# Input projection's feature sum in rounds, with five modulation blocks loaded outside the ring, and a reordered second attention

## The edit

The first four modulation blocks are cut anew: block j now holds the scale and the shift of the features 256 j to 256 j + 255. Blocks 0, 1, 2, 3 and 6 leave the ring; they are loaded to a memory area of their own (`early`; block 6 into the place of block 3). The first three input blocks come in rounds: quarter j of `in1`, `in0` and `in2`, for j from 0 to 3, right after modulation block j, and are multiplied in that order, into six banks. The scaled and shifted features are written back to PSUM and no longer to `Z`. VectorE sums block 6 after the queries' and keys' norm and no longer before it. In the second block ScalarE writes the compressed keys and values twice when it evicts them and makes the second copy of the normed keys, two parts of `ro` have another length, the first two attention logits go ahead of the compressed values, and several counters of finished banks become one.

```diff
+HEAD = ("in1", "in0", "in2")
+EARLY = (0, 1, 2, 3, 6)
-    order = [f"ada{j}" for j in range(4)]
-    for name in [f"in{i}" for i in range(Z1B)] + ["up_pool", ...]:
+    order = list(HEAD)
+    for name in [f"in{i}" for i in range(len(HEAD), Z1B)] + ["up_pool", ...]:
 def quarter_no(name, q):
+    if name in HEAD:
+        return len(HEAD) * q + HEAD.index(name)
...
+        early = region[:, NK * S - 16 * QUARTER:].rearrange("p (b n) -> p b n", n=QUARTER)
...
# SyncE
+            def load(b):
+                if b >= RING:
+                    sp_.wait_ge(left[b % RING], b // RING)
+                sp_.dma_start(ring[:, b % RING, :], quarter_ap(b)).then_inc(loaded[b % RING], 16)
+            for n, j in enumerate(EARLY):
+                if j >= 4:
+                    sp_.wait_ge(sem("ada_summed"), 4)
+                for q in range(QUARTERS):
+                    if n:
+                        sp_.wait_ge(early_loaded[q], 16 * n)
+                    sp_.dma_start(early[:, QUARTERS * min(j, 3) + q, :],
+                                  a["early"][QUARTERS * n + q]).then_inc(early_loaded[q], 16)
+                for b in ((0, 1, 2), (3, 4, 5), (6, 7, 8), range(9, 4 * RING), ())[n]:
+                    load(b)
...
# TensorE
-            norm_transposes("n1", XN1)
-            for j in range(4):
-                wait_used(pe, f"ada{j}")
+            turn_pair(0)
+            for j in range(QUARTERS):
+                pe.wait_ge(sem("ada_added"), j + 1)
                 ada(j)
...
-            for i in range(3):
-                z1(i)
+                for name in HEAD:
+                    z1(int(name[2:]), (j,))
+                if j + 1 < QUARTERS:
+                    turn_pair(j + 1)
+            z1(3, (0, 1))
...
# ScalarE
-            ahead("in0", 0, 1)
-            split_high("n1")
+            for j in range(KC // 2):
+                ahead(HEAD[0], j, 0)
+                act.wait_ge(sem("norm_shifted"), nth_norm("n1", KC // 2, j + 1))
+                act.activation(hTh[:, 2 * j:2 * j + 2, :], PS[:, 3, :].rearrange("p (c s) -> p c s", c=2),
+                               ACT.Copy).then_inc(sem("norm_high"), 1)
+                ahead(HEAD[2], j, 0)
...
# VectorE
             ada(0)
-            for j in range(1, 4):
-                ada(j)
-            dve.wait_ge(sem("ada_summed"), 4)
...
-            split_low("n1", lambda c: adaT[:, 8 + c:9 + c], lambda c: adaT[:, c:c + 1])
-            ada(6)
+            for j in range(KC // 2):
+                four, pair = slice(4 * j, 4 * j + 4), slice(2 * j, 2 * j + 2)
+                dve.wait_ge(sem("ada_summed"), j + 1)
+                link(dve.tensor_tensor(adaT[:, four], PS[:, 2, four], cols[:, b0 + 4 * j:b0 + 4 * j + 4], ALU.add))
+                link(dve.scalar_tensor_tensor(adaT[:, 4 * j:4 * j + 2], adaT[:, 4 * j:4 * j + 2], 1.0,
+                                              cols[:, g0 + 2 * j:g0 + 2 * j + 2], ALU.add, ALU.mult))
+                dve.wait_ge(sem("turned"), turned_by("n1", j + 1))
+                for i in range(2):
+                    ins = dve.tensor_scalar(PS[:, 3, i * S:(i + 1) * S], PS[:, 3, i * S:(i + 1) * S],
+                                            adaT[:, 4 * j + i:4 * j + i + 1], adaT[:, 4 * j + 2 + i:4 * j + 3 + i],
+                                            ALU.mult, ALU.add)
+                ins.then_inc(sem("norm_shifted"), 1)
+                if j + 1 < KC // 2:
+                    ada(j + 1, [0])
+                dve.wait_ge(sem("norm_high"), nth_norm("n1", KC // 2, j + 1))
+                dve.tensor_tensor(hTl[:, pair, :], PS[:, 3, :].rearrange("p (c s) -> p c s", c=2),
+                                  hTh[:, pair, :].bitcast(F32), ALU.subtract).then_inc(sem("norm_split"), 1)
+                if j + 1 < KC // 2:
+                    ada(j + 1, [1, 2, 3])
...
             normed1_heads(slice(0, 9), 3, [(0, 0, 0, H1, 1), (512, K1, H1, 1, 2)], "qk1_normed")
+            ada(6)
...
# second block, TensorE
-            transposes("c2", N2, "n2_filled", 2)
+            transposes("c2", XN2, "z2_kept", 2 * 3)
...
-            transposes("k2", N2, "n2_filled", 3)
+            transposes("k2", N2, "k2_doubled", 2 * T)
...
-            RO_PARTS = (range(0, 3), range(3, 6), range(6, 9), range(9, RT_N))
+            RO_PARTS = (range(0, 3), range(3, 6), range(6, 7), range(7, RT_N))
...
             transposes("pz", PZ, "cmp_probs", 1)
-            pe.wait_ge(sem("turned_kept"), kept_by("pz", KC))
-            pe.wait_ge(sem("rec_gated"), 4)
-            cmp_values(0)
             attention("a2")
...
                 for u in range(n + 3):
+                    if tag == "a2" and u < 2:
+                        kept = (("turned_kept", kept_by("pz", KC // 2)), ("pz_kept_high", KC // 2))[u]
+                        pe.wait_ge(sem(kept[0]), kept[1])
                     if u < n:
                         logits(u)
+                    if tag == "a2" and u == 1:
+                        pe.wait_ge(sem("rec_gated"), 4)
+                        cmp_values(0)
```

More of the change, by code:

```diff
@@ L85 @@
 NCOL = _at
-PAIRED = {"in1": "ada6", "in6": "ada7", "up_pool": "ada8", "out0": "ada5", "out1": "ada10",
+HEAD = ("in1", "in0", "in2")
+EARLY = (0, 1, 2, 3, 6)
+PAIRED = {"in6": "ada7", "up_pool": "ada8", "out0": "ada5", "out1": "ada10",
           "pq1": "ada11"}
 def plan():
-    order = [f"ada{j}" for j in range(4)]
-    for name in [f"in{i}" for i in range(Z1B)] + ["up_pool", "ada9", "ada4", "up_attn", "out0", "out1", "pq0", "pq1"]:
+    order = list(HEAD)
+    for name in [f"in{i}" for i in range(len(HEAD), Z1B)] + ["up_pool", "ada9", "ada4", "up_attn", "out0", "out1", "pq0", "pq1"]:
         order += [name] + [PAIRED[n] for n in [name] if n in PAIRED]
@@ L312, in build_program @@
         multiplied = [sem(f"quarter_multiplied{i}") for i in range(RING)]
+        early_loaded = [sem(f"early_loaded{i}") for i in range(QUARTERS)]
         def wait_loaded(eng, name, q):
@@ L368, in nth_norm, with nth_bank, in_bank @@
             return each * NORMS.index(tag) + n
-        normed1 = Z[:, 0, 0:KC * S].rearrange("p (c s) -> p c s", c=KC)
+        BANKS_DONE = {"up": 0, "out1": 3, "ao1": 4, "oo1": 5, "dn5": 6}
+        def nth_bank(name, n):
+            return BANKS_DONE[name] + n
+        def in_bank(i, t):
+            return t if i == 2 else 4 + (2 * i + t) % 4
         def x_bank(i):
@@ L454, in _ @@
             sp_.dma_start(ones[:, :], a["consts"][:, 2 * P:3 * P]).then_inc(small, 16)
-            for b in range(RING):
-                sp_.dma_start(ring[:, b, :], quarter_ap(b)).then_inc(loaded[b], 16)
+            def load(b):
[12 more added lines that the diff above has]
+                    load(b)
             n = N_QUARTERS // RING
-            with sp_.Fori(1, n) as r:
+            with sp_.Fori(4, n) as r:
                 for i in range(RING):
@@ L512, in ada @@
                     for q in range(4):
-                        last = pe.matmul(PS[:, 7, 4 * j + q:4 * j + q + 1], src[:, q * P:(q + 1) * P], ones[:, 0:1],
+                        last = pe.matmul(PS[:, 2 if j < 4 else 7, 4 * j + q:4 * j + q + 1], src[:, q * P:(q + 1) * P], ones[:, 0:1],
                                          start=True, stop=True)
@@ L523, in token_major @@
             def token_major(name, src, bank, per=2, rows=P, first=True, last=True, inner=NB, c0=0, norm=None,
-                            bank_done=None, quarters=range(QUARTERS), mixed=False):
+                            bank_done=False, quarters=range(QUARTERS), mixed=False):
                 for h in quarters[:-2] if bank_done else quarters:
@@ L558, in token_major @@
                     if (t, o) != outs[-1]:
-                        ins.then_inc(sem(bank_done), 1)
+                        ins.then_inc(sem("bank_done"), 1)
             def feature_major(name, q, width, place, norm=None):
@@ L638, in _, with turn_pair, z1 @@
             pe.wait_ge(sem("small_loaded"), SMALL_ALL)
-            norm_transposes("n1", XN1)
-            for j in range(4):
-                wait_used(pe, f"ada{j}")
-                ada(j)
[L644 to L647, removed]
-            for i in range(3):
-                z1(i)
+            for row in ("norm_scaled_first", "norm_scaled_second"):
+                pe.wait_ge(sem(row), nth_norm("n1", 2, 1))
+            def turn_pair(j):
+                if j == 2:
+                    for row in ("norm_scaled_first", "norm_scaled_second"):
+                        pe.wait_ge(sem(row), nth_norm("n1", 2, 2))
+                if j:
+                    pe.wait_ge(sem("norm_split"), nth_norm("n1", KC // 2, j))
+                for c in (2 * j, 2 * j + 1):
+                    for t in range(T):
+                        last = pe.transpose(PS[:, 3, (c % 2) * S + t * P:(c % 2) * S + (t + 1) * P],
+                                            XN1[:, t, c * P:(c + 1) * P], ident[:, :])
+                last.then_inc(sem("turned"), 1)
+            def z1(i, quarters=range(QUARTERS)):
```

(112 more changed lines are left out.)

19 lines of the change are left out of this document (7 added, 12 removed).

## The computation

```python
ada = c @ w_ada + b_ada                       # 1024 -> 6 * 1024
shift1, scale1, gate1, shift2, scale2, gate2 = split(ada, 6)
h = rms_norm(x, g_norm1) * (1 + scale1) + shift1
z = h @ w_in                                  # 1024 -> 3524: q, k, v, iq, ik, iw, pool, gates
...                                           # top-k attention, pooling, w_out, expert layer
proj = rms_norm(x, norm1_g) @ w_in_2          # second block: rx, rgate, q, kc, vc, ks, vs, kw, vw, ...
y_rnn = (rg_lru(rx) * gelu(rgate)) @ w_rnn_out
k_cmp, v_cmp = compress(kc), compress(vc)     # 15 compressed keys of each of 4 groups
o = g0 * attn(q, k_cmp, v_cmp) + g1 * attn(q, ks, vs) + g2 * attn(q, kw, vw)
```

## The kernel as it stood

| | before |
|---|---|
| median of three runs | 1653.56 us (1649.99 to 1655.81) |
| the profiled execution's own time, beside its span | 1656.26 us, 1654.4 us |
| TensorE busy, mean granted clock | 1556.4 us (94%), 0.977 |
| VectorE, ScalarE, GpSimd busy | 1101.6, 840.4, 1103.9 us |
| 16 DMA engines: moved, mean rate | 280.07 MB, 169 GB/s |
| TensorE busy, 0 to 40 us in tens | 0.00, 4.64, 2.73, 2.70 us |
| TensorE busy, 40 to 80 us in tens | 5.58, 10.00, 8.31, 8.22 us |
| DMA share, 20 to 80 us in tens | 0.91, 0.89, 0.56, 0.53, 0.63, 0.81 |

### Its profile

The page is one execution under the profiler, slowest core; times in us unless marked ns, Lnnn a source line. Parts: engine busy times, 40 slices in busy tenths (PEclk is TensorE's granted clock), DMA queues, the critical chain, the costliest instruction groups (busy, mean ns, idle before and its releaser), DMA issues. The chain is left out here.

```text
span 1654.4 us, 27016 instructions
## 1 busy us (share of the span) xinstructions
PE 1556.4 (94%) x9679; PEld 1359.3 (82%) x9679; DVE 1101.6 (67%) x1666; ACT 840.4 (51%) x1437; POOL 1103.9 (67%) x453
## 2 busy tenths in 40 slices
PE   2898898999999999999999999999999988999999
PEld 2685537999999999988888888888888756799987
DVE  5563645999937777768888888761756275368850
ACT  1454215555566666655445554547764354554443
POOL 0771006889986666658888888855985621688896
PEclk9999789999999999999999999999999889999999
DMA  7665355455454444435555555545554510455554
GB/s 278 207 230 203 127 181 201 165 178 178 153 190 141 140 141 141 141 127 190 190 194 193 196 190 191 198 141 176 192 192 140 166 52 26 153 179 182 187 179 140
DMA packets 77397, 280.07 MB, mean 169 GB/s; under 512 B 8577, under 2 KB 9089, under 8 KB 77186
## 3 DMA queue, kind: packets, MB, share of 16 engines
q1 hardware_dynamic: 76592, 276.68, 49.3%
q10 hardware_dynamic: 722, 2.27, 0.4%
HBM read 277.86 MB, written 1.05 MB: 169 GB/s over the span
## 5 line engine op out<-in xcount | busy, mean ns | idle before, releaser
L2071 POOL TENSOR_TENSOR low<-ring,high 128x1024 fp32r<-128x1024 f32 x449 | 1103.7, 2470 | 539.9 <-ACT high L977 539.3
L977 ACT ACTIVATE high<-ring 128x1024 fp32r<-128x1024 f32 x449 | 472.8, 1058 | 438.1 <-PE PS L346 381.7
L344 PE MATMUL PS<-hTh,high 128*128 128x256 f32 (+1 forms) x1648 | 472.7, 287 | 9.7 <-POOL low L2071 7.5
L346 PE MATMUL PS<-hTh,low 128*128 128x256 f32 (+1 forms) x1648 | 467.9, 284 | 0.0
L345 PE MATMUL PS<-hTl,high 128*128 128x256 f32 (+1 forms) x1648 | 467.8, 284 | 0.0
L344 PE MATMUL PS<-high,hTh 128*128 128x512 f32 x940 | 370.6, 394 | 14.4 <-POOL low L2071 5.9
L345 PE MATMUL PS<-low,hTh 128*128 128x512 f32 x940 | 367.9, 391 | 0.0
L346 PE MATMUL PS<-high,hTl 128*128 128x512 f32 x940 | 367.8, 391 | 0.0
L1801 DVE TENSOR_TENSOR hTl<-region,hTh 128x256 fp32r<-128x256 f32 x128 | 289.2, 2261 | 57.9 <-ACT hTh L1231 57.9
L344 PEld LDWEIGHTS PS<-hTh,high 128*128 128x128 f32 (+1 forms) x1648 | 316.3, 192 | 13.0 <-POOL low L2071 9.2
L345 PEld LDWEIGHTS PS<-hTl,high 128*128 128x128 f32 (+1 forms) x1648 | 316.2, 192 | 0.0
(11 more groups left out here) (283 smaller groups left out, 1535.1 us busy)
## 6 DMA issues: line engine op xcount, KB each, us to landing
ring<-in_stream SPq DMA_DIRECT2D x523, 512.0 KB, 3.3
X<-in_x SPq DMA_DIRECT2D x1, 1024.0 KB, 5.1
region<-in_band ACTq DMA_DIRECT2D x1, 1024.0 KB
result<-X SPq DMA_DIRECT2D x4, 256.0 KB, 2.0
region<-in_skeys ACTq DMA_DIRECT2D x1, 512.0 KB
region<-in_consts ACTq DMA_DIRECT2D x1, 352.0 KB, 3.4
region<-in_wpool ACTq DMA_DIRECT2D x1, 256.0 KB
cols<-in_cols SPq DMA_DIRECT2D x1, 208.0 KB, 5.1
```

Source lines behind the costliest of these rows:

```text
L344: pe.matmul(out_, sh, mh, start=start, stop=False, **kw)
L346: return pe.matmul(out_, sl, mh, start=False, stop=stop, **kw)
L977: act.activation(high[:, b % RING, :], ring[:, b % RING, :], ACT.Copy).then_inc(rounded[b % RING], 1)
L2071: pool.tensor_tensor(low[:, b % RING, :], ring[:, b % RING, :], high[:, b % RING, :].bitcast(F32), ALU.subtract).then_inc(left[b % RING], 1)
```

## Measured

Change in run time: +0.84%.

The changed kernel took 1666.66 us (median of four runs, 1662.36 to 1670.72); the kernel before, run beside it, took 1651.78 us (1649.09 to 1655.81). The ratio is 1.0084 with a 95% interval of 1.0059 to 1.0108: slower by 0.84% (14.9 us between the two medians), and outside the forecast range of 1641 to 1659 us.

The account below looks back on a forecast made before the run. Until the third input block is multiplied, a chain through the modulation blocks was taken to set the time. Savings of 1.5 + 3 + 1.5 = 6 us, less 2 for block 6, gave 1649.5 us, range 1641 to 1659.

Parts of the forecast that it names:

- The head in rounds: Front, to the third input block: four rounds of at least 15.4 us, some 17 if stretched; 1.5 us saved.
- The term that failed: Ahead of the index scores: 2 us dropped from the 6 us gain for a late block-6 sum on VectorE.
- The counter-case: Rounds and scores: GpSimd stretches VectorE's steps over 2.4 us, TensorE waits some 12 us more, 1659 us; slower had 0.22.
- The second block: Second block: hidden 3.0 us wait plus earlier attention logits, entered in the sum as 3 + 1.5 us saved.
- 3.0 us wait: Second block, turning of the compressed logits' probabilities: two more output quarters ahead of it hide the wait, 3 us saved.
- earlier logits: Second block: first attention logits no longer stand behind the compressed values, estimated at another 1 to 2 us.
- key copies: Second block: copies taken off VectorE end on no long wait; no gain entered in the sum.

Follow-up runs that it names:

- second part alone: Kernel before with only the second block's reordered ro parts, ScalarE doubled copies and earlier logits, front untouched: 1643.19 us, ratio 0.9946.
- four kernels with separate blocks: Changed kernel (1666.66 us), and it with block 6 behind block 7 (1648.11), only past the scores (1656.53), or GpSimd's splits cut short (1650.47).

## Looking back

### Why the prediction was wrong

The main cause: block 6's modulation sum was put on VectorE between the keys' norm and the index scores, in a stretch where GpSimd splits weights without a pause. Its eight steps took 13.9 us instead of 6, the norm ahead of them 9.28 us instead of 2.66, and TensorE's pooling product waited 14.3 us for the scores, where the kernel before has no such wait. With that one call moved behind block 7's sum the kernel took 1648.11 us instead of 1666.66: 18.6 us (19 us by their ratios to the kernel before, 0.9968 and 1.0084). With GpSimd's splits there cut to 8 of 1024 columns and the order untouched, one run took 1650.47 us and the wait was gone.

- **The head in rounds: right in its total, partly by luck in its parts.** The forecast was rounds of at least 15.4 us, 17 where GpSimd stretches VectorE, an end of the third input block between 80 and 85 us instead of 84.40, and 1.5 us saved. The rounds took 15.1 to 16.0 us, and the block was evicted at 82.47 us, 1.9 us earlier. VectorE's six sum steps took 10.7 us of each of the first three rounds, 11 having been forecast. But the 36 products took 9.9 to 11.1 us of TensorE, not 8.2: 7 to 14 of them in each round were issued 0.43 us apart, the rest 0.23. Turning, sums and waiting took 4.3 to 5.2 us, not 7.2. The long sum steps were just covered because the products ran slowly: in the first round the steps ended at 36.5 us and the products, begun at 26.06 us, at 37.3 us; in 8.2 us they would have ended at 34.3 us, by estimate. VectorE's timeline of the changed kernel, 8 to 92 us, shows a round's shift, sum and the next shifts:

```profile
25.83 10.70 DVE L1634 SCALAR_TENSOR_TENSOR region<-region,cols 128x512 f32<-128x512 f32 x6
...
38.98 1.00 DVE L1662 TENSOR_SCALAR PS<-PS,adaT 128x256 f32<-128x256 f32 x2
...
54.07 1.00 DVE L1662 TENSOR_SCALAR PS<-PS,adaT 128x256 f32<-128x256 f32 x2
...
69.91 1.00 DVE L1662 TENSOR_SCALAR PS<-PS,adaT 128x256 f32<-128x256 f32 x2
```

- **The term that failed:** "of which I drop 2 for a late block-6 sum on VectorE in front of the index scores". With the sum moved the kernel was 18.6 us faster, and that is what this term measured. The stretching by GpSimd was read from the trace before (four steps in 7.22 us), applied to the rounds, and left out here, although in the kernel before GpSimd was busy 18.06 us of 80 to 100 us and 13.49 us of the next 20 us. Two sums were missing. One is the norm: it took 6.6 us more, which alone does no harm, since with block 6 moved it stayed at 9.26 us and TensorE waited 0.4 us. The other is VectorE's deadline: it had idled only 5.2 us before the scores at 99.18 us, and the pooling product of the changed kernel could have started at 107.2 us. 104.1 us for the end of the norm, 13.9 for block 6 and 3.5 for the scores is 121.5 us, 14 late. With the sum moved only past the scores, that wait fell to 0.4 us but the kernel still took 1656.53 us: the modulation sum behind it came late, and a product of the seventh input block, whose quarters share the ring with it, waited 8.5 us.
- **The counter-case came closest.** It had GpSimd stretch VectorE's steps to over 2.4 us in every round and ahead of the scores, some 12 us more waiting and 1659 us. In the rounds the stretching was covered, ahead of the scores it was not: 14.3 us there alone.
- **The second block: right in sign, too small.** Forecast were 4.5 us, from a 3.0 us wait and 1 to 2 us of earlier logits, with the key copies ending on no long wait. That part alone was worth 9.2 us. The wait fell from 3.0 to 0.4 us, but the key copies did end on one: eight steps took 19.98 us beside GpSimd's splits and held TensorE for 2.4 us; four of them on ScalarE left 9.87 us and no wait. The earlier logits showed no gain (78.3 and 78.0 us for the stretch behind them). The larger part was the compressed logits: with two quarters of `ro` moved behind them they came 6.0 us earlier on this path, not 3. The 3.0 us wait understated the room beside the softmax, because the products ahead of it ran slowly: two quarters took 8.4 us there (granted clock 0.75 from 1316 to 1327 us), and four took 11.2 us with the part alone (granted clock 1.00).
- **What stays open.** With block 6 moved the whole change still takes 4.9 us more than its second part alone (1648.11 and 1643.19 us; the intervals of their ratios to the kernel before, 0.9944 to 0.9991 and 0.9927 to 0.9966, overlap). Up to the expert layer's first query (the peer query) the front is not seen to lose it: that is copied at 258.13 us in the one and 257.38 us in the other. Right behind it the traces do differ: from there to the first activation of the expert layer it is 35.4 us in the kernel before and 34.4 us with the second part alone, but 37.4 to 40.4 us in the four kernels with separate blocks. In the first 20 us of this stretch the DMA engines moved 226 GB/s with block 6 moved and 262 with the second part alone; in the next 20 us TensorE's granted clock was 0.74 in the one and 1.00 in the other. Why the quarters come more slowly there was not tried. In the traces of the kernels with separate blocks the main queue's packets fill 53.0 to 53.5% of the span for the same 276.68 MB, against 49.3 and 49.8% without them; whether that costs time was not tried.

On the stretched steps the Trainium skill ("SBUF — State Buffer", section "Who interferes with whom") says that a VectorE instruction with two inputs in SBUF (the on-chip memory), or in one of its two-port modes, contends with a GpSimd instruction that reads SBUF for a shared pair of ports, and that this pair is locked for one of them, not shared. The traces agree: a 0.75 us step took 2.73 us beside splits of 2.4 to 2.6 us, and 0.75 us without them.

### What to carry to other kernels

A piece of work moved to another place of an engine must be priced at the rate of that place, with what its neighbour does there, and set against every deadline behind it: a sum of 6 us, priced at 2 us in front of the scores, took 14 us there, where VectorE had 5 us of idle time. A stretching that was seen in one place of the trace belongs in every sum where the same two engines are busy. And a gain at one end can hide a loss at the other: parts of a bundled change are better judged one by one (here -9.2 us for the second block, +18.6 us for the place of block 6, and +4.9 us with wide bounds for the rest).

### What the runs showed that was not expected

Not every VectorE step is stretched beside GpSimd's splits. With block 6 moved, the scores ran from 103.62 us inside a row of splits that lasted from 93.15 to 112.96 us, and kept their 0.34 to 0.5 us a step: one of their inputs is in PSUM, TensorE's output memory. The selection's steps (0.29 us before, at 102.7 to 108 us beside GpSimd's splits) kept theirs too, while a `tensor_scalar` from SBUF to SBUF with one tensor input took 2.62 us instead of 0.48 us.

TensorE's clock was also lower behind the long wait. In the changed kernel the granted clock was 0.77 in the 20 us with most of the wait and 0.81 in the next 20 us, and 1.00 in both before. 1.00 is the upper of its two levels, 2.4 GHz, throughout; in the lower windows part of the time was spent at 1.2 GHz (windows of the changed kernel; busy time of the engines, clock, share of the DMA engines, GB/s):

```profile
100.00:120.00 20.00, 7.24 (x32) 5.65 (x31) 19.61 (x16) 4.95 (x6) 14.37 (x6) 0.77 0.59 182
120.00:140.00 20.00, 18.41 (x69) 15.13 (x70) 18.55 (x59) 3.78 (x5) 4.67 (x2) 0.81 0.16 52
```

The pooling product behind the wait, in TensorE's timeline of the changed kernel:

```profile
121.59 6.73 PE L732 MATMUL PS<-region 128*128 128x256 f32 x16 [14.35 <-DVE region L1712]
```

Before, the same sixteen products took 3.61 us, from 108.40 us on. From there to the sixth block's eviction it was 14.5 us before and is 17.7 us here. So the 14.3 us wait cost some 3 us more than itself.
